# One decoder step on one core: the expert rows of the last layer gathered in two parts, the last expert's rows placed by a one-hot product

## The chip, the cores and the metric

The kernel runs on one core of one Trainium2 chip. The metric is the device time of one execution in microseconds (us). A core has TensorE for matrix products, VectorE and ScalarE for element-wise work, GpSimd and SyncE; each has its own queue of instructions, and semaphores order them against one another. Transfers run on DMA engines that all queues share.

## The reference

One inference step of a two-layer decoder trunk for 256 prompt tokens and 32 sample tokens (8 sequences of 4), model width 1024, all in float32. Layer 0 has an RG-LRU mixer, attention into 256 memory tokens and a dense feed-forward; layer 1 has a Mamba-2 SSD mixer, the same attention, and a layer of eight experts of which each token takes two. A final RMSNorm follows. The change is in the expert layer and the norm behind it:

```python
def moe_swiglu(h, w_router, w1, w3, w2):
    logits = (h @ w_router).astype(jnp.float32)
    top_vals, top_idx = lax.top_k(logits, TOP_K)
    gates = jax.nn.softmax(top_vals, axis=-1)
    dense_gate = jnp.sum(jax.nn.one_hot(top_idx, N_EXPERTS, dtype=jnp.float32) * gates[..., None], axis=-2)
    ...
    for ex in range(1, N_EXPERTS):
        out = out + dense_gate[..., ex:ex + 1] * swiglu(h, w1[ex], w3[ex], w2[ex])
    return out
```

An expert's inner width is 3584; its three matrices hold 44 MB. The step then is x += moe(RMSNorm(x)) and y = RMSNorm(x).

## The kernel before

Weights come from memory in chunks of 128 x 1024 floats (512 KB). SyncE's queue issues each load as soon as one of 7 raw buffers is free. ScalarE copies a chunk to its high part (`w_hi`, L1114), VectorE subtracts to get the low part (`w_lo`, L1778), and TensorE makes each product as three (high x high, low x high, high x low: L1890, L1891, L1892). Seven high and low buffers stand between them. `ahead(n)` on ScalarE and on VectorE makes the parts up to chunk n before the next other instruction of that engine.

The tokens are held three tiles high: TOK is 128, 128 and 32 rows. The router gives each token two experts and a place (`pos`) in each expert's block of 128 slots. `own_rows` computes the two row numbers of each token (`row_i`); GpSimd scatters the tokens' normed rows to `x_rows` in memory, block e + 1 for expert e. Slots past 128 go to later blocks, which only the second pass, `experts(1)` under `If(over > P)`, computes. With this input it is not run; every engine takes the branch around it.

`experts(0)` runs eight experts: for each, 7 groups f of 8 up chunks (gate and up product), a silu on ScalarE (`sil`), the gate product on VectorE (`ge`, L1819), a turn on TensorE (transposes, L2390) and the high and low halves of the result; then 28 down chunks into two PSUM banks (5 and 6). The output of an expert (`ye`) is copied from PSUM by ScalarE at the start of the next one and stored by GpSimd in block e + 1 of `y_rows`. The first expert's rows don't come from memory but from a one-hot product with `sel0`. Six of its chunks are halved in advance (NPRE); VectorE's further small work is put between its weight halves there, one function after each: `own_rows`, `normed_rows` three times, `gate_weights`.

After the last expert: ScalarE copies `ye` (L1165), GpSimd stores it (L2588), waits for it, reads the highest count of slots (`overflow`), branches, and `bring_back` gathers two rows for each token (six indirect DMAs, L2595). VectorE adds them with their gate weights to `x_tok` (L1841), ScalarE squares and sums each token tile (L1175) and takes the root (L1178), VectorE takes the reciprocal and the last product (L1849, L1850), and ScalarE's queue stores three tiles (L1182).

## Time and profile before

| | |
|---|---|
| median of 3 runs | 1918.74 us (1916.78 to 1923.05) |
| the profiled execution, its own time | 1923.44 us |
| its span, first to last instruction | 1921.9 us |
| TensorE busy, matmuls | 1833.9 us (95%) |
| VectorE busy | 1470.5 us (77%) |
| ScalarE busy | 1226.0 us (64%) |
| GpSimd busy | 188.4 us (10%) |
| granted TensorE clock, mean | 0.981 |

The busy times are sums over the span; matmuls are pipelined, so a busy TensorE is not one at its peak. The granted clock is the share of full speed (2.4 GHz) that the chip gave TensorE. "Idle before" with a releaser is how long the engine had stood when the instruction began, and whose end let it go.

### The profile page before, as it was taken

To read this page: it belongs to the slowest core of one execution; us is meant where nothing else is said; L and a number is where in the kernel's file an instruction comes from. 1 tells how busy PE (TensorE), PEld (TensorE's weight loads), DVE (VectorE), ACT (ScalarE), POOL (GpSimd) and SP (SyncE) were. 2 spreads that over 40 slices of the span, in tenths; PEclk is the share of its full clock that TensorE was granted. 3 is DMA by queue.
4 is the path that set the end of the run, shared out by engine and by line. 5 is a ranking of instruction groups with operands and counts; after the bars stand their busy time and mean duration, and the time that the engine had idled before them with its cause. 6 is when DMAs were issued, how large, how long until landed. Compare 5 with 4: busy or idle time off the path is not lost.

```text
span 1921.9 us, 31974 instructions
## 1 busy us (share of the span) xinstructions
PE 1833.9 (95%) x10932; PEld 1579.7 (82%) x10932; DVE 1470.5 (77%) x1789; ACT 1226.0 (64%) x1595; POOL 188.4 (10%) x226
## 2 busy tenths in 40 slices
PE   7999989999899998989999999999999999999993
PEld 7998889999799777978788888888888888888882
DVE  7698456663597568536898888888988899888894
ACT  6685254443575255325787878878788787887872
POOL 3021120001134411201200000000000000000001
PEclk9999999999899999998999999999999999999997
DMA  8647869654443931765899999999999999999993
GB/s 301 232 140 267 317 239 387 237 166 148 154 138 127 332 136 47 275 252 226 314 390 380 367 363 382 360 386 363 372 382 357 366 389 367 384 356 373 374 368 118
DMA packets 151252, 558.90 MB, mean 291 GB/s; under 512 B 16512, under 2 KB 16512, under 8 KB 149840
## 3 DMA queue, kind: packets, MB, share of 16 engines
q1 hardware_dynamic: 139392, 508.71, 71.5%
q10 hardware_dynamic: 6976, 28.97, 3.7%
q0 software_dynamic: 4752, 19.65, 2.8%
q8 instruction: 59, 0.97, 0.2%
q14 instruction: 73, 0.60, 0.1%
HBM read 520.74 MB, written 36.52 MB: 290 GB/s over the span
## 4 chain that ended last, share of the span: by engine, by line
PE 80%; issue 7%; DVE 6%; DMA 3%; ACT 2%; POOL 1%; POOLq 0%; SPq 0%; DVEq 0%; ACTq 0%
PE ps L1890 24%; PE ps L1891 24%; PE ps L1892 23%; DVE w_lo L1196 1%; PE ps L2219 1%; PE ps L2390 1%; DMA raw<-in_experts 1%; PE ps L1989 1%; PE ps L2020 1%; DMA raw<-in_stream 1%; DVE w_lo L1778 1%; DMA y_rows<-ye 1%; PE ps L2011 0%; PE ps L2036 0%; POOL rt L2436 0%
## 5 line engine op out<-in xcount | busy, mean ns | idle before, releaser
L1778 DVE TENSOR_TENSOR w_lo<-raw,w_hi 128x1024 fp32r<-128x1024 f32 x666 | 786.2, 1221 | 49.0 <-ACT w_hi L1114 45.4
L1114 ACT ACTIVATE w_hi<-raw 128x1024 fp32r<-128x1024 f32 x666 | 701.7, 1061 | 166.0 <-PE ps L1892 134.1
L1890 PE MATMUL ps<-w_hi,xe_hi 128*128 128x512 f32 x896 | 359.0, 401 | 1.1 <-DVE xe_lo L1223 0.9
L1892 PE MATMUL ps<-w_hi,xe_lo 128*128 128x512 f32 x896 | 354.4, 396 | 0.0
L1891 PE MATMUL ps<-w_lo,xe_hi 128*128 128x512 f32 x896 | 354.3, 395 | 0.0
L762 ACT ACTIVATE w_hi<-raw 128x1024 fp32r<-128x1024 f32 x212 | 221.0, 1051 | 161.3 <-PE ps L1892 99.0
L1196 DVE TENSOR_TENSOR w_lo<-raw,w_hi 128x1024 fp32r<-128x1024 f32 x212 | 264.6, 1256 | 69.7 <-ACT w_hi L762 68.7
L1890 PE MATMUL ps<-h_hi,w_hi 128*128 128x288 f32 x928 | 277.5, 299 | 7.6 <-DVE h_lo L1223 4.2
L1891 PE MATMUL ps<-h_lo,w_hi 128*128 128x288 f32 x928 | 275.8, 297 | 0.0
L1892 PE MATMUL ps<-h_hi,w_lo 128*128 128x288 f32 x928 | 275.4, 297 | 0.0
L1890 PEld LDWEIGHTS ps<-w_hi,xe_hi 128*128 128x128 f32 x896 | 168.6, 188 | 40.7 <-DVE w_lo L1778 1.5
L1892 PEld LDWEIGHTS ps<-w_hi,xe_lo 128*128 128x128 f32 x896 | 168.6, 188 | 40.7
L1891 PEld LDWEIGHTS ps<-w_lo,xe_hi 128*128 128x128 f32 x896 | 168.7, 188 | 38.1
L1890 PEld LDWEIGHTS ps<-h_hi,w_hi 128*128 128x128 f32 x928 | 176.2, 190 | 16.0 <-issue 14.7
L1890 PE MATMUL ps<-w_hi,gt_hi 128*128 128x512 f32 x448 | 178.8, 399 | 0.0
L1892 PE MATMUL ps<-w_hi,gt_lo 128*128 128x512 f32 x448 | 177.3, 396 | 0.0
L1891 PE MATMUL ps<-w_lo,gt_hi 128*128 128x512 f32 x448 | 177.3, 396 | 0.0
L1891 PEld LDWEIGHTS ps<-h_lo,w_hi 128*128 128x128 f32 x928 | 176.5, 190 | 0.2
L1892 PEld LDWEIGHTS ps<-h_hi,w_lo 128*128 128x128 f32 x928 | 176.2, 190 | 0.0
L1892 PEld LDWEIGHTS ps<-w_hi,gt_lo 128*128 128x128 f32 x448 | 84.4, 188 | 20.2
L1891 PEld LDWEIGHTS ps<-w_lo,gt_hi 128*128 128x128 f32 x448 | 84.4, 188 | 19.4
L1890 PEld LDWEIGHTS ps<-w_hi,gt_hi 128*128 128x128 f32 x448 | 84.4, 188 | 19.4
(430 smaller groups left out, 2520.3 us busy)
## 6 DMA issues: line engine op xcount, KB each, us to landing
raw<-in_experts SPq DMA_DIRECT2D x672, 512.0 KB, 5.5
raw<-in_stream SPq DMA_DIRECT2D x253, 512.0 KB, 4.8
rest<-in_stream SPq DMA_DIRECT2D x28, 512.0 KB, 7.3
x_rows<-zeros ACTq DMA_DIRECT2D x1, 13824.0 KB, 60.3
out_ssd_s<-s_new ACTq DMA_DIRECT2D x16, 512.0 KB, 7.1
y_rows<-ye POOLq DMA_DIRECT2D x9, 512.0 KB, 7.0
home<-in_stream SPq DMA_DIRECT2D x8, 512.0 KB, 8.9
xs<-x_rows POOLq DMA_DIRECT2D x8, 512.0 KB, 4.9
```

What stands on the lines that cost most here:

```text
L762: act.activation(w_hi[:, o % HL, :], landing_place(k), ACT.Copy).then_inc(hi_done, 1)
L1114: act.activation(w_hi[:, (NSPLIT + p) % HL, :], raw[:, slot, :], ACT.Copy) \
L1196: dve.tensor_tensor(w_lo[:, o % HL, :], landing_place(k), w_hi[:, o % HL, :].bitcast(F32), ALU.subtract).then_inc(lo_done, 1)
L1778: dve.tensor_tensor(w_lo[:, (NSPLIT + p) % HL, :], raw[:, (NRING + p) % RAW, :], w_hi[:, (NSPLIT + p) % HL, :].bitcast(F32), ALU.subtract) \
L1890: pe.matmul(out, l_hi, r_hi, start=start, stop=False)
L1891: pe.matmul(out, l_hi, r_lo, start=False, stop=False)
L1892: return pe.matmul(out, l_lo, r_hi, start=False, stop=stop)
L1989: a = pe.matmul(out[:, tt * NMEM:(tt + 1) * NMEM], q[:, j, tt * P:(tt + 1) * P], kt[:, j, :], start=(dd == 0), stop=(dd == 1))
L2020: a = pe.matmul(out, vt[:, m, j * P:(j + 1) * P], prt[:, m, j // 2, :], start=(m == 0), stop=(m == 1))
L2219: a = pe.matmul(out[:, j * n:(j + 1) * n], adt_s[half][0:n, tt, 4 * hb + j:4 * hb + j + 1].broadcast_to([n, n]), tri_r[:, :], start=(j == ...
L2390: a = pe.transpose(ps[:, 4, k * P:(k + 1) * P], ge[:, f % 2, k * P:(k + 1) * P], ident)
```

## The change

The gathers are made in two parts. Rows of experts 0 to 6 in the first pass are gathered by GpSimd as soon as expert 6's rows are stored, while the last expert runs; a token whose row isn't among them is given row 255 and weight 0 (`parts`, `known`, `row_part`, `g_part`). They land in three new places (`made`) and VectorE adds them (`add_rows`) behind its last weight half. The last expert's output is no longer stored: ScalarE and VectorE make its high and low halves (`ye_hi`, `ye_lo`), TensorE multiplies them by a one-hot matrix (`sel_t`, made from `sel7` before the first expert), and VectorE adds six halves of token tiles from PSUM with the weight `g7`. Rows of the second pass are gathered inside the `If`. GpSimd's `Else` goes. Before the first expert, the two logits' difference moves from ahead of the experts to the place after VectorE's first weight half, and its exponential on ScalarE to just ahead of the first silu. A load of the root's table is put behind ScalarE's last weight copy.

```diff
--- before.py
+++ after.py
+        sel_t = at("sel_t", [NT], F32R, tail)
+        ye_hi = at("ye_hi", [D], F32R, o_g)
+        ye_lo = at("ye_lo", [D], F32R, o_g + 4096)
+        made_0 = at("made_0", [3, D], F32, S[3])
+        made_1 = at("made_1", [2, D], F32, S[0])
+        made_2 = at("made_2", [D], F32, S[3] + 69632)
+        made = [[made_0[:, m, :] for m in range(3)], [made_1[:, 0, :], made_1[:, 1, :], made_2[:, :]]]
+        known = [at(f"known{i}", [2, 3], F32, o_r + 3104 + 32 * i) for i in range(2)]
...
+
+        LAST_EARLY, FIRST_LATE = NE * P - 0.5, FIRST_BLOCK[1] * P - 0.5
+        UNKNOWN = 2.0 * P - 1
+        Y_DONE = KD + GROUPS
+        HALVES_SUMMED = 6
+        HALVES = [(0, 0), (1, 0), (0, 1), (1, 1), (2, 0), (2, 1)]
+        HALF_BANK = {(0, 0): 0, (0, 1): 1, (1, 0): 2, (1, 1): 3, (2, 0): 4, (2, 1): 7}
...
@@ -1123,10 +1146,10 @@
 
                 rows_hi(0)
                 if c == 0:
-                    act.wait_ge(xp_done, 1)
-                    act.activation(v12[:, 3, :], v12[:, 2, :], ACT.Exp).then_inc(xpe_done, 1)
-
-                def expert(e, done):
+                    act.wait_ge(full, ALL_FULL + 4)
+                    act.activation(sel_t[:, :], ps[:, 4, 0:NT], ACT.Copy).then_inc(x_tok_done, 1)
+
+                def expert(e, done, between=False):
...
                         ahead(8 * f + 4 + HL - 1)
+                        if between and f == 0:
+                            act.wait_ge(xp_done, 1)
+                            act.activation(v12[:, 3, :], v12[:, 2, :], ACT.Exp).then_inc(xpe_done, 1)
                         act.wait_ge(s.used, e * CPE + 8 * f + 4 + HL)
                         act.wait_ge(s.g, e * FB + f + 1)
                         act.activation(sil[:, f % 2, :], ps[:, f % 2, :], ACT.Silu).then_inc(s.silu, 1)
@@ -1157,21 +1183,28 @@
                     ahead(CPE)
...
                 if c == 0:
-                    expert(0, NPRE)
+                    expert(0, NPRE, True)
...
-                act.wait_ge(s.used, nv * CPE + HL)
-                act.wait_ge(s.y_free, nv + 1)
-                act.activation(ye[:, :], ps[:, 5:7, :], ACT.Copy).then_inc(s.ye, 1)
...
 
             experts(0)
             over = overflow(act)
+            act.activation(unread[:, :], eps[:, 0:1], ACT.Sqrt)
+            act.wait_ge(PASSES[0].used, NE * CPE + HL)
+            for half in range(2):
+                act.activation(ye_hi[:, half * 512:half * 512 + 512], ps[:, 5 + half, :], ACT.Copy) \
+                    .then_inc(yh_done, 1)
             with act.If(over > P):
...
-                act.wait_ge(sum_done, m + 1)
+                act.wait_ge(sum_done, (4, 4, 6)[m])
                 act.activation(y_rows[0:n, 2 * m, :], x_tok[0:n, m, :], ACT.Square,
                                accum_out=ss[0:n, m:m + 1]).then_inc(ss_done, 1)
...
             link(dve.tensor_reduce(cmax[:, :], b, AX.X, ALU.max))
             dve.engine_nop().then_inc(dve_freed, 1)
-            dve.tensor_tensor(cmp1[:, :, 0, :], m1[:, :, :], lg[:, :, :], ALU.mult)
-            link(dve.tensor_tensor(cmp1[:, :, 1, :], m2[:, :, :], lg[:, :, :], ALU.mult))
-            dve.tensor_reduce(v12[:, 0, :], cmp1[:, :, 0, :], AX.X, ALU.add)
-            link(dve.tensor_reduce(v12[:, 1, :], cmp1[:, :, 1, :], AX.X, ALU.add))
-            link(dve.tensor_tensor(v12[:, 2, :], v12[:, 1, :], v12[:, 0, :], ALU.subtract))
-            dve.tensor_tensor(v12[:, 2, :], v12[:, 2, :], rs_tok[:, :], ALU.mult).then_inc(xp_done, 1)
+            for m, (_, n) in enumerate(TOK):
+                dve.scalar_tensor_tensor(sel7[0:n, m, :], par("iota")[0:n, :], pos[0:n, m, NE - 1:NE],
...
                                          g_ffn_row[:, first:last], ALU.mult, ALU.mult).then_inc(dve_freed, 1)
+
+            def two_logits():
+                dve.tensor_tensor(cmp1[:, :, 0, :], m1[:, :, :], lg[:, :, :], ALU.mult)
+                link(dve.tensor_tensor(cmp1[:, :, 1, :], m2[:, :, :], lg[:, :, :], ALU.mult))
+                dve.tensor_reduce(v12[:, 0, :], cmp1[:, :, 0, :], AX.X, ALU.add)
+                link(dve.tensor_reduce(v12[:, 1, :], cmp1[:, :, 1, :], AX.X, ALU.add))
+                link(dve.tensor_tensor(v12[:, 2, :], v12[:, 1, :], v12[:, 0, :], ALU.subtract))
...
                 link(dve.reciprocal(g12[:, 0, :], v12[:, 0, :]))
-                dve.tensor_tensor(g12[:, 1, :], g12[:, 0, :], v12[:, 3, :], ALU.mult)
+                link(dve.tensor_tensor(g12[:, 1, :], g12[:, 0, :], v12[:, 3, :], ALU.mult))
+
+            def parts():
+                dve.tensor_tensor(g7_parts[:, 0, :], m1[:, :, NE - 1], g12[:, 0, :], ALU.mult)
+                link(dve.tensor_tensor(g7_parts[:, 1, :], m2[:, :, NE - 1], g12[:, 1, :], ALU.mult))
+                dve.tensor_tensor(g7[:, :], g7_parts[:, 0, :], g7_parts[:, 1, :], ALU.add)
+                dve.tensor_scalar(known[0][:, :, :], own_row[:, :, :], LAST_EARLY, None, ALU.is_lt)
+                link(dve.tensor_scalar(known[1][:, :, :], own_row[:, :, :], FIRST_LATE, None, ALU.is_gt))
+                for i in range(2):
+                    dve.tensor_tensor(g_part[i][:, :, :], g12[:, :, :], known[i][:, :, :], ALU.mult)
+                    link(dve.scalar_tensor_tensor(row_f[i][:, :, :], own_row[:, :, :], -UNKNOWN, known[i][:, :, :],
+                                                  ALU.add, ALU.mult))
+                    dve.tensor_scalar(row_part[i][:, :, :], row_f[i][:, :, :], UNKNOWN, None, ALU.add) \
+                        .then_inc(row_done, 1)
+
+            def add_rows(i, done):
+                for m, (_, n) in enumerate(TOK):
+                    dve.wait_ge(rows_back[m], 32 * (i + 1))
+                    for k in range(2):
+                        dve.scalar_tensor_tensor(x_tok[0:n, m, :], made[k][m][0:n, :], g_part[i][0:n, k, m:m + 1],
+                                                 x_tok[0:n, m, :], ALU.mult, ALU.add).then_inc(done, 1)
+                        first = HALVES_SUMMED if i else 0
+                        dve.wait_ge(done, first + 2 * m + k + 1)
...
 
                 if c == 0:
                     dve.wait_ge(act_freed, FREED[KEY["ht", 5]][1])
-                    expert(0, NPRE, [own_rows] + [lambda m=m: normed_rows(m) for m in range(3)] + [gate_weights])
+                    expert(0, NPRE, [two_logits, own_rows] + [lambda m=m: normed_rows(m) for m in range(3)]
+                           + [gate_weights, parts])
                 with dve.Fori(1 - c, nv) as e:
                     expert(e, 0)
...
             experts(0)
             over = overflow(dve)
+            add_rows(0, early_done)
+            for half in range(2):
+                cols = slice(half * 512, half * 512 + 512)
+                dve.wait_ge(yh_done, Y_DONE + half + 1)
+                lo_half(ye_lo[:, cols], ps[:, 5 + half, :], ye_hi[:, cols], yl_done)
+            for i, (m, half) in enumerate(HALVES):
+                n, cols = TOK[m][1], slice(half * 512, half * 512 + 512)
+                dve.wait_ge(full, ALL_FULL + 4 + i + 1)
+                dve.scalar_tensor_tensor(x_tok[0:n, m, cols], ps[0:n, HALF_BANK[m, half], :], g7[0:n, m:m + 1],
+                                         x_tok[0:n, m, cols], ALU.mult, ALU.add).then_inc(sum_done, 1)
             with dve.If(over > P):
                 experts(1)
+                add_rows(1, sum_done)
                 dve.nop()
-            for m, (_, n) in enumerate(TOK):
-                dve.wait_ge(rows_back[m], 32)
-                for k in range(2):
-                    a = dve.scalar_tensor_tensor(x_tok[0:n, m, :], y_rows[0:n, 2 * m + k, :], g12[0:n, k, m:m + 1],
-                                                 x_tok[0:n, m, :], ALU.mult, ALU.add)
-                    if k == 0:
-                        link(a)
-                a.then_inc(sum_done, 1)
...
@@ -2367,6 +2432,10 @@
                     rows_of(5, 8)
                     for b in (2, 3, 4):
                         settled(b)
+                    pe.wait_ge(sel_done, 9)
+                    for m, (c0, n) in enumerate(TOK):
+                        a = pe.transpose(ps[:, 4, c0:c0 + n], sel7[0:n, m, :], ident[0:n, 0:n])
+                    a.then_inc(full, 1)
...
@@ -2414,11 +2483,19 @@
 
             experts(0)
             over = overflow(pe)
+            pe.wait_ge(x_tok_done, 1)
+            pe.wait_ge(PASSES[0].xl, 2 * (VIRTUAL[0][1] + 1))
+            for m, half in HALVES:
+                c0, n = TOK[m]
+                cols = slice(half * 512, half * 512 + 512)
+                pe.wait_ge(yl_done, Y_DONE + half + 1)
+                out = ps[0:n, HALF_BANK[m, half], :]
+                pe.matmul(out, sel_t[:, c0:c0 + n], ye_hi[:, cols], start=True, stop=False)
+                pe.matmul(out, sel_t[:, c0:c0 + n], ye_lo[:, cols], start=False, stop=True).then_inc(full, 1)
             with pe.If(over > P):
...
-            pe.wait_ge(PASSES[0].xl, 2 * (VIRTUAL[0][1] + 1))
...
                     pool.sem_inc(s.y_free, 1)
-                pool.wait_ge(s.ye, nv + 1)
...
-                pool.wait_ge(s.y_out, 16 * (nv + 1))
-
-            def bring_back(blocks):
-                made = t["y_rows"][0:blocks, :, :].rearrange("v p d -> (v p) d")
...
+
+            def bring_back(i, blocks):
+                rows = t["y_rows"][0:blocks, :, :].rearrange("v p d -> (v p) d")
                 for m, (_, n) in enumerate(TOK):
                     for k in range(2):
-                        pool.indirect_dma_start(y_rows[0:n, 2 * m + k, :], None, made,
-                                                bass.IndirectOffsetOnAxis(row_i[0:n, k, m:m + 1], 0)) \
+                        pool.indirect_dma_start(made[k][m][0:n, :], None, rows,
+                                                bass.IndirectOffsetOnAxis(row_part[i][0:n, k, m:m + 1], 0)) \
                             .then_inc(rows_back[m], 16)
 
             experts(0)
+            pool.wait_ge(row_done, 3)
+            bring_back(0, NE)
             over = overflow(pool)
             with pool.If(over > P):
                 experts(1)
-                bring_back(ROWS_BLOCKS - 1)
-                pool.nop()
-            with pool.Else():
-                bring_back(FIRST_BLOCK[1] - 1)
+                pool.wait_ge(sum_done, 6)
+                bring_back(1, ROWS_BLOCKS - 1)
                 pool.nop()
             pool.nop()
```

## Rows read from the trace of the kernel before

**Rows 1.** Windows of busy time (PE, PEld, DVE, ACT, POOL); then clock, DMA share, GB/s.

```profile
1200.00:1500.00 300.00, 300.00 (x1336) 242.94 (x1335) 267.83 (x250) 238.66 (x251) 2.15 (x4) 1.00 0.99 370
...
1895.00:1900.00 5.00, 0.00 (x0) 0.00 (x0) 0.00 (x0) 0.00 (x0) 1.49 (x2) 0.72 0.20 56
```

**Rows 2.** The page's group of the high-part copies: busy, mean ns, idle, releaser.

```profile
L1114 ACT ACTIVATE w_hi<-raw 128x1024 fp32r<-128x1024 f32 x666 | 701.7, 1061 | 166.0 <-PE ps L1892 134.1
```

**Rows 3.** TensorE timeline: the last matmul.

```profile
1891.44 0.40 PE L1892 MATMUL ps<-w_hi,gt_lo 128*128 128x512 f32 x1
```

**Rows 4.** The chain that ended last, tail: start us, us, what.

```profile
1893.19 2.89 DMA y_rows<-ye
...
1896.98 1.23 issue
...
1902.01 8.12 DMA y_rows<-y_rows,row_i
```

**Rows 5.** The gathers in the view of tile y_rows: duration ns min/median/max, first and last start.

```profile
L2595 POOL DMA_INDIRECT y_rows<-y_rows,row_i x6: 855/938/982, 1898.2 to 1904.4; - x6
...
L2584 POOL DMA_DIRECT2D y_rows<-ye x1: 536/536/536, 1772.1 to 1772.1; - x1
```

**Rows 6.** ScalarE timeline, tail: start us, us, engine, line, op, tiles.

```profile
1891.88 1.02 ACT L1165 ACTIVATE ye<-ps 128x1024 f32<-128x1024 f32 x1 [8.74 <-PE ps L1892]
...
1912.80 1.06 ACT L1175 ACTIVATE y_rows<-x_tok 128x1024 f32<-128x1024 f32 x1 [2.65 <-DVE x_tok L1841]
...
1913.98 0.29 ACT L1178 ACTIVATE rms<-ss,small 128x1 f32<-128x1 f32 x1
```

**Rows 7.** VectorE timeline, tail.

```profile
1883.17 1.23 DVE L1778 TENSOR_TENSOR w_lo<-raw,w_hi 128x1024 fp32r<-128x1024 f32 x1 [0.17 <-ACT w_hi L1114]
...
1910.16 5.10 DVE L1841 SCALAR_TENSOR_TENSOR x_tok<-y_rows,g,x_tok 128x1024 f32<-128x1024 f32 x4 [2.80 <-DMA y_rows<-y_rows,row_i]
...
1917.96 0.14 DVE L1849 RECIPROCAL inv<-rms 32x1 f32<-32x1 f32 x1
1918.14 1.27 DVE L1850 SCALAR_TENSOR_TENSOR y_rows<-x_tok,inv,g_row 32x1024 f32<-32x1024 f32 x1
```

**Rows 8.** VectorE timeline, from the router to the first expert.

```profile
914.13 1.32 DVE L1223 TENSOR_TENSOR xe_lo<-ps,xe_hi 128x512 fp32r<-128x512 f32 x2 [0.64 <-ACT xe_hi L1121]
...
919.35 0.17 DVE L1748 TENSOR_TENSOR row<-pos,small 128x24 f32<-128x24 f32 x1
...
920.86 1.21 DVE L1778 TENSOR_TENSOR w_lo<-raw,w_hi 128x1024 fp32r<-128x1024 f32 x1
...
932.87 0.68 DVE L1819 TENSOR_TENSOR ge<-sil,ps 128x512 f32<-128x512 f32 x1
```

**Rows 9.** ScalarE timeline, the same stretch.

```profile
913.50 1.23 ACT L1121 ACTIVATE xe_hi<-ps 128x512 fp32r<-128x512 f32 x2 [9.09 <-PE ps L2328]
914.75 1.28 ACT L1127 ACT_TABLE_LOAD   x1
```

**Rows 10.** TensorE timeline, first expert: the matmuls that waited.

```profile
914.96 0.49 PE L1890 MATMUL ps<-w_hi,xe_hi 128*128 128x512 f32 x1 [0.86 <-DVE xe_lo L1223]
...
933.60 0.66 PE L2390 MATMUL ps<-small,ge 128*128 128x128 f32 x4 [1.20 <-DVE ge L1819]
```

**Rows 11.** TensorE timeline, later in the first expert.

```profile
959.28 0.66 PE L2390 MATMUL ps<-small,ge 128*128 128x128 f32 x4 [0.95 <-DVE ge L1819]
```

**Rows 12.** Windows, as in rows 1: start of the first and of the last expert.

```profile
935.00:945.00 10.00, 10.00 (x44) 8.03 (x43) 8.21 (x8) 7.05 (x8) 1.56 (x3) 1.00 1.03 415
1780.00:1795.00 15.00, 15.00 (x68) 12.13 (x67) 13.36 (x13) 11.91 (x13) 0.00 (x0) 1.00 1.02 401
```

**Rows 13.** VectorE timeline, last expert: its second gate product.

```profile
1794.41 0.68 DVE L1819 TENSOR_TENSOR ge<-sil,ps 128x512 f32<-128x512 f32 x1
```

**Rows 14.** TensorE timeline, last expert: the turn that reads it.

```profile
1798.57 0.60 PE L2390 MATMUL ps<-small,ge 128*128 128x128 f32 x4
```

**Rows 15.** DMA issues at the last expert's start: count, KB each, median us to landing.

```profile
raw<-in_experts SPq DMA_DIRECT2D x23, 512.0 KB, 5.8
```

33 lines of the change are left out of this document (28 added, 5 removed).

## The prediction

> **What bounds the kernel now.** I read the windows of busy time first. In the steady expert stage TensorE is busy in the whole stretch at a granted clock of 1.00, with 1336 matmuls in 300 us, 0.225 us each [rows 1]; an expert has 84 chunks of 6 matmuls and 36 turns, 540 in all, so 121 us, or 1.44 us a chunk. The DMA engines are almost as full (share 0.99, 370 GB/s). Which of the two sets the pace is read from the page's group of high-part copies: most of ScalarE's waiting, 134.1 of 166.0 us, is for TensorE to give a weight buffer back [rows 2]. So the experts are bound by TensorE, with a thin reserve on the DMA side. Anything that leaves TensorE fed costs nothing there.
>
> After the last matmul, at 1891.44 + 0.40 = 1891.84 [rows 3], TensorE does nothing; 30.1 us remain to the end of the span, 1921.9. The chain of waits shows what fills them: the store of the last expert's rows to memory, 2.89 us, the pause behind GpSimd's branch, 1.23 us, and a gather that lands after 8.12 us [rows 4]. The six gathers are issued between 1898.2 and 1904.4 [rows 5]. Then come, per token tile, ScalarE's square, accumulator read and root (1912.80 to 1913.98 + 0.29, so 1.47 us) [rows 6], and VectorE's six adds at 5.10 / 4 = 1.28 us and three last products [rows 7].
>
> **The change in the tail.** The store, the branch on GpSimd, and all six gathers leave the chain. VectorE's last weight half ends at 1883.17 + 1.23 = 1884.40 [rows 7], and ScalarE stands idle 8.74 us before its last copy [rows 6]. Into VectorE's gap go the six adds of gathered rows: 6 x 1.28 us and a handover each, 7.8 us, from 1884.4 to 1892.2. They cover 7.4 us of TensorE's last chunks almost exactly, so what sticks out, 0.4 us, is covered by ScalarE's first copy below. The root table load on ScalarE moves into its idle time and costs nothing. Then, from the last matmul:
>
> ScalarE copies the two halves of the last expert's output. Two 512-column copies took 1.23 us at the start [rows 9], so they are done at 1892.5 and 1893.1. VectorE makes the two low halves (two took 1.32 us [rows 8]): at 1893.2 and 1893.9. TensorE's one-hot products are two matmuls of 512 columns for each of six halves, about 0.45 us a half at the pace of [rows 1], less than VectorE's 0.68 us for a 512-column product read from PSUM [rows 13]; I take 0.70 for its multiply-add. The first product is ready at about 1894.0, and six sums end at 1894.0 + 4.2 = 1898.2. ScalarE may start the first tile after the fourth, at 1896.8, and ends the three at 1898.3, 1899.8 and 1901.2. VectorE now passes its own branch between the sums and the last products. In the profile of before no engine but GpSimd waits behind one, for 1.23 us [rows 4]. [...] Each is a reciprocal and a product, 1.45 us from 1917.96 to 1919.41 [rows 7]: 1903.4. From the last product's end to the end of the span before took 1921.9 - 1919.4 = 2.5 us, so 1905.9. The tail falls from 30.1 to 14.1 us: 16.0 us less.
>
> The granted clock stays full for a while after TensorE stops and averages 0.72 from 1895 to 1900 [rows 1], while TensorE has run nothing since 1891.84. The first one-hot product comes 1.5 us after the last expert matmul, so I expect it at 2.4 GHz. If it ran at the 1.2 GHz level, a half would take 0.9 us in place of 0.70, 1.2 us more in all.
>
> [...]
>
> **The change at the start of the experts.** Before the first expert, three selections of the last expert's slots (128 columns each) replace six small instructions; I count the two as equal, at under 1 us each. Three transposes follow on TensorE, about 0.45 us, but its first expert matmul waited 0.86 us for VectorE anyway [rows 10]. ScalarE loses a table load of 1.28 us here [rows 9] and gains a copy of 288 columns, so its first weight copy starts about 0.95 us earlier; the load comes back a few chunks later.
>
> VectorE gets more to do among its weight halves. Ten small instructions took 919.35 to 920.86, 1.51 us [rows 8], so 0.15 us each. The two logits (6, moved) cost 0.9 us and the split of rows and weights (11, new) 1.6 us: 2.5 us, less 0.95 us of earlier start, so VectorE's first gate product, at 932.87 before [rows 8], comes 1.5 us later. TensorE had already waited 1.20 us for it [rows 10]. So it stands 1.5 us longer there.
>
> Is that paid at the end? From 935 to 945 the DMA share is 1.03 at 415 GB/s [rows 12], because the rows of x_rows go out and the weight queue is behind. TensorE is then stopped again by late weights, and as late as 959.28 it stood 0.95 us for a gate product [rows 11]. If the DMA engines set that moment, the 1.5 us are swallowed. I charge 0.3 us (bounds 0 and 2.5, the latter if nothing is swallowed and ScalarE's gain is lost). GpSimd's scatter starts about 1 us later with 100 us to spare.
>
> **The gathers in the last expert.** GpSimd is behind no one: it issues the store of expert 6's rows at 1772.1 [rows 5] and, when they have landed, six gathers from about 1779. They move 2 x 288 rows of 4 KB, 2.36 MB, as before, but now beside the weights. From 1780 to 1795 the DMA engines are full, 401 GB/s [rows 12]. At 415 GB/s the gathers take 5.7 us from the weight stream. The reserve: a chunk lands 5.8 us after its issue [rows 15]; a raw buffer comes round after 7 chunks of 1.44 us, 10.1 us, less 1.06 us for its copy [rows 2] and 1.23 us for its low half [rows 7], so some 2.0 us are spare. The gate product of 1794.41 ends at 1795.09 [rows 13] and TensorE reads it at 1798.57 [rows 14]: 3.5 us more. Together 5.5 us against 5.7. I charge 0.3 us; bounds 0 and 6.5, the latter if the gathers hold the engines for the 12 us that they took in the tail, from 1898.2 to about 1910.1 [rows 4, 5]. By 1891 a lag of this size is made up, since the stream runs at 415 GB/s where 370 is needed.
>
> [...]
>
> **Sum.** -16.0 + 0.3 + 0.3 = -15.4 us: the span goes from 1921.9 to 1906.5. The profiled execution lasted 1923.44 us, 4.7 above the median of 1918.74, within the spread of the runs. Off the median: 1903.3 us.
>
> **Rivals.**
> A, the forecast. For it: each tail term has its row, and the two gaps that hide the adds are in the trace. Chance 0.62; own range 1900.5 to 1906.
> B, the late first gate product is not swallowed: TensorE keeps 1.5 to 2.5 us of delay. For it: TensorE waited at exactly this point [rows 10]. Against it: DMA was full behind it [rows 12]. 1904.5 to 1906; 0.13.
> C, the gathers starve the weight stream: TensorE stands 1 to 6.5 us in the last expert. For it: the share of 1.02 there [rows 12]. 1904 to 1909.5; 0.12.
> D, the tail is longer by a slow code fetch behind VectorE's branch and half-clock products: 3 us, 1906; 0.08.
> E, slower than before: the gathers of single rows, some 72 of which (one in eight of 576) all name one placeholder row, run so slowly beside the weights that they hold the DMA engines for over 5.5 + 15.7 = 21.2 us, plus what the measurement can tell. The place is from 1779 on. At 28 us TensorE stands 22.5 us and the time is 1925.5. Against it: in the tail the six took 12 us at most. 0.03.
> F, the rows come too late or the hand-overs of the tail cost as much as the chain they replace, so that it does not do what it says: 1917; 0.02.
>
> Run to run the kernel differs by 0.3%, 5.8 us, so a smaller change can't be told from none. A, B, D and most of C lie beyond it: faster 0.92; same 0.05 (F and the far end of C); slower 0.03. The range takes A, B and most of C and D with the spread of a median, some 2 us: 1900 to 1908.
>
> **What would show it.** In the profile after: no DMA between ScalarE's last copies and the output stores; six adds on VectorE from 1884 on that end within 0.5 us of the last matmul; twelve matmuls of 512 columns about 1.5 us after it at a spacing near 0.23 us; span end about 14 us after the last expert matmul. The wait of TensorE at the first gate product should read 2.7 us in place of 1.20, and the one near 959 should shrink or vanish. In the last expert, ScalarE should wait for weights between 1785 and 1800, and TensorE hardly at all. Wrong would be: adds that wait for gathers, a TensorE gap of over 1 us near 1798, or over 2 us between VectorE's last sum and its next instruction.

## The result, and the profile after

| | before | after |
|---|---|---|
| median | 1926.84 us (20 runs, 1916.78 to 1939.93) | 1912.8 us (20 runs, 1906.0 to 1922.7) |
| ratio, 95% interval | 1 | 0.9934 [0.9915, 0.9954] |
| the profiled execution: time, span | 1923.44, 1921.9 us | 1909.54, 1908.0 us |
| first expert matmul | 914.96 | 911.12 |
| from there to the end of the last expert's last matmul ("stage") | 976.88 | 981.65 |
| from there to the end of the span ("tail") | 30.06 | 15.23 |

The change makes the kernel faster, by 0.0066 x 1926.84 = 12.7 us (8.9 to 16.4). The forecast was 15.4 us faster, which lies inside; the absolute time, 1903.3 us with a range to 1908, was missed. The span's 13.9 us are -14.83 in the tail, +4.77 in the stage and -3.84 ahead of the first expert. This last part grows in steps long before any changed instruction: at 569 us of the kernel before, ScalarE's high-part copies already come 4.2 us earlier in the kernel after. So what the profiles lay to the change is 14.83 - 4.77 = 10.1 us.

ScalarE's timeline of the kernel after, in the tail (answers to [rows 6]):

```profile
1884.09 1.28 ACT L1196 ACT_TABLE_LOAD   x1
...
1892.81 1.08 ACT L1199 ACTIVATE ye_hi<-ps 128x512 fp32r<-128x512 f32 x2 [7.22 <-PE ps L1958]
1895.29 1.28 ACT L1208 ACT_TABLE_LOAD   x1 [1.39 <-issue]
1897.85 1.06 ACT L1208 ACTIVATE y_rows<-x_tok 128x1024 f32<-128x1024 f32 x1 [1.28 <-DVE x_tok L1906]
...
1899.01 1.28 ACT L1211 ACT_TABLE_LOAD   x1
1900.31 0.29 ACT L1211 ACTIVATE rms<-ss,small 128x1 f32<-128x1 f32 x1
...
1903.05 2.29 ACTq L1215 DMA_DIRECT2D out_x<-y_rows  x3
```

VectorE's, in the same stretch (answers to [rows 7]):

```profile
1885.25 7.86 DVE L1828 SCALAR_TENSOR_TENSOR x_tok<-made,g_part,x_tok 128x1024 f32<-128x1024 f32 x6
1893.51 1.29 DVE L1256 TENSOR_TENSOR ye_lo<-ps,ye_hi 128x512 fp32r<-128x512 f32 x2 [0.40 <-ACT ye_hi L1199]
1895.09 4.03 DVE L1906 SCALAR_TENSOR_TENSOR x_tok<-ps,g,x_tok 128x512 f32<-128x512 f32 x6 [0.29 <-PE ps L2494]
1900.71 0.16 DVE L1915 RECIPROCAL inv<-rms 128x1 f32<-128x1 f32 x1 [1.59 <-ACT rms L1211]
...
1903.68 1.27 DVE L1916 SCALAR_TENSOR_TENSOR y_rows<-x_tok,inv,g_row 32x1024 f32<-32x1024 f32 x1
```

And TensorE's: the last expert matmul, the first and the last of the twelve one-hot products:

```profile
1892.37 0.40 PE L1958 MATMUL ps<-w_hi,gt_lo 128*128 128x512 f32 x1
1894.34 0.47 PE L2493 MATMUL ps<-ye_hi,sel_t 128*128 128x512 f32 x1 [1.57 <-DVE ye_lo L1256]
...
1896.96 0.40 PE L2494 MATMUL ps<-ye_lo,sel_t 128*32 128x512 f32 x1
```

Up to the last sum the tail is the one forecast: the six adds lie under TensorE's last chunks and end at 1893.11, nothing comes from memory, the products run at 0.23 us, and the sums end at 1895.09 + 4.03 = 1899.12, 6.35 us behind the last matmul (forecast 6.36). Behind that the rows show what the forecast had not: ScalarE loads tables three times, although the first load was put there to make the others needless. Two come again behind the branch, the last between the first tile's square and its root.

In the last expert, TensorE's timeline (the turn of [rows 14], then the matmuls behind it):

```profile
1798.03 1.12 PE L2459 MATMUL ps<-small,ge 128*128 128x128 f32 x4 [2.64 <-DVE ge L1881]
...
1799.80 0.63 PE L1958 MATMUL ps<-w_hi,xe_lo 128*128 128x512 f32 x1
1800.22 0.63 PE L1956 MATMUL ps<-w_hi,xe_hi 128*128 128x512 f32 x1
```

Windows, columns as in [rows 1], and the DMA issues from 1768 to 1800, as in [rows 15]:

```profile
1780.00:1795.00 15.00, 15.00 (x69) 12.05 (x67) 9.27 (x9) 7.33 (x8) 5.18 (x4) 1.00 1.03 381
1795.00:1810.00 15.00, 12.36 (x50) 9.73 (x49) 13.10 (x13) 12.97 (x14) 0.00 (x0) 0.89 1.03 406
1798.00:1801.00 3.00, 2.97 (x9) 2.57 (x10) 3.00 (x3) 2.56 (x3) 0.00 (x0) 0.50 1.03 410
```

```profile
raw<-in_experts SPq DMA_DIRECT2D x18, 512.0 KB, 9.2
made<-y_rows,row_part POOLq DMA_INDIRECT x6, 10.8
```

The DMA engines are full at about the same rate as before, but some of it is now the gathers': VectorE and ScalarE get through 9 and 8 instructions in 15 us where 13 and 13 stood in [rows 12], a weight chunk lands 9.2 us after its issue in place of 5.8, and at the second turn TensorE stands 2.64 us. Then it runs for 3 us at a granted clock of 0.50, its matmuls 0.43 us apart in place of 0.23. From its first turn to the end of its last matmul the last expert takes 109.2 us where it took 104.9.

Two readings say how late the weights were. The chunk that the second gate product waits for was issued at 1781.66 and landed at 1794.96; in the kernel before the same chunk went from 1784.34 to 1790.00. The DMA issues from 1781.5 to 1782 of the kernel after, then from 1784 to 1784.5 of the kernel before:

```profile
raw<-in_experts SPq DMA_DIRECT2D x1, 512.0 KB, 13.3
```

```profile
raw<-in_experts SPq DMA_DIRECT2D x1, 512.0 KB, 5.7
```

From 1780 to 1790 of the kernel after the gathers (queue 0) have nearly as much of the engines as the weights (queue 1); columns are packets, MB and share. And from 1792 to 1796, while the last gathers land, full engines move only 298 GB/s (411 from 1788 to 1792 in the kernel before):

```profile
q1 hardware_dynamic: 642, 2.33, 57.9%
q0 software_dynamic: 481, 1.77, 44.4%
```

```profile
1792.00:1796.00 4.00, 3.39 (x15) 2.40 (x13) 1.22 (x1) 1.16 (x2) 0.00 (x0) 1.00 1.03 298
```

Counted from the last expert's first turn (1783.59 after, 1786.92 before), the chunk landed 8.3 us late, its gate product ended 6.2 us late and the turn began 2.8 us late. VectorE's timeline of the kernel after has this gate product:

```profile
1797.29 0.68 DVE L1881 TENSOR_TENSOR ge<-sil,ps 128x512 f32<-128x512 f32 x1
```

The other 0.5 us of the 4.77 lie in the first expert (88.1 us to its last turn before, 88.6 after), whose first turn waits 2.69 us as forecast (2.7):

```profile
930.88 1.11 PE L2459 MATMUL ps<-small,ge 128*128 128x128 f32 x4 [2.69 <-DVE ge L1881]
```

**Which numbers are compared below.** Executions of one and the same kernel start their experts either at 911 to 915 us or at 921 to 925 us (last section), and the medians carry that as well. So the effects of a few microseconds are read in the profiles, from the first expert matmul on. There they repeat: the kernel after, run once more (next section), had a stage of 981.49 and a tail of 15.15 us, 0.16 and 0.08 off.

### The profile page after: what moved, and what is told of

The parts are those of the page before. It is cut to its first block, busy times and chain, and to the rows that moved or that the text cites. A ratio compares the mean times of both kernels' runs of the same rounds, so it can differ in the third digit from the quotient of the medians.

```text
span 1908.0 us, 32033 instructions
## 1 busy us (share of the span) xinstructions
PE 1835.7 (96%) x10947; PEld 1579.2 (83%) x10947; DVE 1479.0 (78%) x1811; ACT 1229.5 (64%) x1600; POOL 188.9 (10%) x225
## 4 chain that ended last, share of the span: by engine, by line
PE 84%; DVE 8%; DMA 3%; ACT 3%; issue 1%; POOL 1%; SPq 0%; DVEq 0%; ACTq 0%; POOLq 0%
PE ps L1956 25%; PE ps L1957 25%; PE ps L1958 25%; DMA raw<-in_experts 2%; DVE w_lo L1229 1%; PE ps L2459 1%; DVE w_lo L1839 1%; DMA raw<-in_stream 1%; PE ps L2285 1%; PE ps L2055 1%; PE ps L2086 1%; PE ps L2077 0%; PE ps L2102 0%; POOL rt L2513 0%; PE ps L2257 0%
## 5 line engine op out<-in xcount | busy, mean ns | idle before, releaser
L1956 PEld LDWEIGHTS ps<-h_hi,w_hi 128*128 128x128 f32 x928 | 175.0, 189 | 16.4 <-issue 14.7
```

The costliest lines, as they stand in the source:

```text
L1956: pe.matmul(out, l_hi, r_hi, start=start, stop=False)
```

## The experiments

Edits are against the kernel after. "Stage" and "tail" are as in the first table.

**The kernel after again**, no edit.

> The changed kernel again, as the measure for the others on this chip. From the first expert's first matmul to the last expert's last one the first profile of it has 981.6 us against 976.9 before, and behind that a tail of 15.2 against 30.1 us. If these differences belong to the change they repeat within 1 us: expert stage 981 to 982.5 us, with TensorE pauses of about 2.6 us at the first expert's first gate product and at the last expert's second. If they are chance of one execution, the expert stage comes back near 977. The 3.8 us by which the first expert started earlier lie ahead of all changed code: they should not repeat. Time against before: ratio 0.993 to 0.995.

Median 1919.98 of 12, ratio to before 0.9958 [0.9931, 0.9984]. Pauses of 2.69 and 2.65 us, stage 981.49, tail 15.15. The first expert began at 912.16, early again, against the expectation. But here too the lead over the kernel before had grown to 3.3 us by 569 us, in unchanged code, so the change doesn't explain it.

**The gathers spread over the last expert**, one every 11 chunks:

```diff
+                        if i == 0:
+                            pool.wait_ge(PASSES[0].used, (NE - 1) * CPE + HL + 10 + 11 * (2 * m + k))
                         pool.indirect_dma_start(made[k][m][0:n, :], None, rows,
```

> The six gathers are issued 11 chunks (15.8 us) apart, from the last expert's chunk 10 on. Theory 1, the burst of gathers starves the weight stream, which is behind anyway at an expert's start, and the pause drops the clock: the pause of 2.6 us and the half-clock stretch after it vanish, expert stage 4.2 us shorter than the changed kernel's, 977.4 us, time 0.2% less. Rival, the gathers of scattered rows are slow by themselves or disturb GpSimd and VectorE wherever they run: each gather now costs TensorE a little, in sum the same 4 us. Tail unchanged at 15.2 us in both.

Median 1915.68 of 12, ratio 0.9938 [0.9908, 0.9969]. The pause and the half clock are gone, and the stage is 977.52, 4.0 less than in the repeat. The windows that held them, of this kernel:

```profile
1790.00:1805.00 15.00, 15.00 (x68) 12.06 (x68) 14.03 (x14) 12.30 (x13) 1.79 (x1) 1.00 1.03 410
1805.00:1820.00 15.00, 15.00 (x70) 12.17 (x69) 13.88 (x14) 12.03 (x14) 0.96 (x1) 1.00 1.03 409
```

The DMA share is the same 1.03; only the bunching is away. So the six gathers together, not their bytes over the expert, cost the 4 us: the chunk of the second gate product now lands 1.5 us late in place of 8.3.

**The burst in the middle of the last expert**, one wait ahead of `bring_back(0, NE)`:

```diff
+            pool.wait_ge(PASSES[0].used, (NE - 1) * CPE + HL + 40)
             bring_back(0, NE)
```

> The six gathers in one burst as in the changed kernel, but issued after the last expert's chunk 40. Theory 1a, what starves the weights is the burst on top of the backlog that every expert's start leaves: at chunk 40 the weight stream has its full reserve, 5.5 us against 5.7 us of gathers, and TensorE pauses for less than 1 us with the clock full, stage 977.5 to 978.5 us. Theory 1b, the burst alone is enough wherever it falls: a pause of over 2 us with a half-clock stretch, stage 981 us. Tail 15.2 us in both.

One run, 1910.3 us, stage 982.16. The stop has gone with the burst, to the seventh and last turn, and it is longer:

```profile
1854.22 1.11 PE L2459 MATMUL ps<-small,ge 128*128 128x128 f32 x4 [3.47 <-DVE ge L1881]
```

The burst is enough by itself; a backlog from an expert's start isn't needed. The seventh turn is a tight place: in the kernel before it begins 0.67 us behind the end of its gate product, the second one 3.5 us.

**The gathers made twice**, the second six behind the first (GpSimd waits for the first to land, VectorE for both):

```diff
             bring_back(0, NE)
+            for m in range(3):
+                pool.wait_ge(rows_back[m], 32)
...
+                                            bass.IndirectOffsetOnAxis(row_part[0][0:n, k, m:m + 1], 0)) \
+                        .then_inc(again, 16)
```

> The burst of gathers at the last expert's start is made twice, the same rows to the same places; nothing else changes. If the pause is what the gathers take from the weight stream beyond its reserve, the second burst has no reserve left and costs its whole 5.7 us in TensorE pauses, plus further half-clock stretches: stage 987 to 990 us against 981.5. If the pause came from a single event at the expert's start, and not from the bytes, the stage stays within 1.5 us of 981.5.

One run, 1912.28 us, stage 983.54: 2.05 more than the repeat, where neither theory had put it. TensorE's waits in the last expert's first half:

```profile
1809.66 0.66 PE L2461 MATMUL ps<-small,ge 128*128 128x128 f32 x4 [2.00 <-DVE ge L1882]
1817.88 0.50 PE L1958 MATMUL ps<-w_hi,xe_hi 128*128 128x512 f32 x1 [1.97 <-DVE w_lo L1840]
```

The first burst alone stopped nothing here, and so one burst has no fixed price. The traces show what becomes of it. For the turn at which TensorE stopped, the table has how late the weight chunk landed that its gate product waits for, how late the gate product ended and how late the turn began, in us, against the kernel before and counted from the last expert's first turn. The half clock's share is one minus the granted clock, summed over its stretch.

| kernel | turn | chunk | gate product | turn begins | pause | half clock takes | whole last expert |
|---|---|---|---|---|---|---|---|
| after; again | 2 | 8.3; 8.3 | 6.2; 6.2 | 2.8; 2.8 | 2.64; 2.65 | 1.71; 1.71 | 4.3; 4.4 |
| VectorE's branch earlier (below) | 2 | 7.6 | 5.6 | 2.1 | 1.97 | 1.71 | 3.7 |
| root load behind the branch (below) | 2 | 7.1 | 5.0 | 1.6 | 1.40 | 0 | 1.6 |
| logits ahead again (below) | 2 | 6.7 | 4.6 | 1.2 | 1.06 | 0 | 1.3 |
| small work later (below) | 2 | 6.5 | 4.4 | 1.0 | 0.85 | 0 | 1.1 |
| load behind, no branches (below) | 3 | 6.1 | 4.6 | 1.2 | 0.94 | 0 | 1.3 |
| gathers twice | 3 | 7.8 | 5.6 | 2.2 | 2.00 | 0 | (two pauses) 6.4 |
| burst in the middle | 7 | 5.5 | 4.2 | 3.6 | 3.47 | 1.71 | 5.0 |

At the second turn each kernel loses 2.1 us of the delay between chunk and gate product and 3.4 us between gate product and turn. So a reserve of 5.5 us is there in full, and what a burst costs is the chunk's delay beyond it. At the seventh turn the reserve is 1.9 us, which is why the smallest delay has the longest pause. The first burst of this kernel made the chunk of the second gate product 4.6 us late, less than the reserve. Why one and the same burst makes a chunk 6.5 us late in one execution and 8.3 in another stays open; in the two with 8.3 the chunk had been issued 0.65 and 1.29 us late already, in the others 0.55 at most.

**Root table load behind the branch.** The small root activation moves from ahead of `If` to behind it:

```diff
             over = overflow(act)
-            act.activation(unread[:, :], eps[:, 0:1], ACT.Sqrt)
...
                 act.wait_ge(sum_done, 12)
                 act.nop()
+            act.activation(unread[:, :], eps[:, 0:1], ACT.Sqrt)
```

> The small root that loads ScalarE's table comes behind the branch around the second pass, no longer ahead of it. Theory 1, the table loaded ahead is lost at the point where the two ways meet, and the changed kernel pays for two further loads, one of them (1.28 us, between the first square and its root) in the chain: now one load falls in ScalarE's idle time, and the tail is 1.2 us shorter, 13.9 to 14.1 us. Rival, VectorE's own branch or its fetch holds the last products: the tail shrinks by less than 0.6 us. Expert stage as the changed kernel's.

Median 1918.44 of 12, ratio 0.9949 [0.9919, 0.998]. One load in place of three, in idle time, and ScalarE's first root is done at 1906.87 + 0.29 = 1907.16; yet VectorE's reciprocal starts only at 1908.40 (timelines of ScalarE and VectorE):

```profile
1903.31 1.28 ACT L1204 ACT_TABLE_LOAD   x1 [1.58 <-issue]
...
1906.87 0.29 ACT L1211 ACTIVATE rms<-ss,small 128x1 f32<-128x1 f32 x1
...
1908.40 0.16 DVE L1915 RECIPROCAL inv<-rms 128x1 f32<-128x1 f32 x1 [1.45 <-issue]
```

Tail 14.49, 0.66 under the repeat; 13.9 to 14.1 was expected. The sums had ended at 1906.95, so VectorE stood 1.45 us, for 1.24 of them with its input ready. The next kernel shows that this is the branch.

**No second pass and no branches**, on top of the last kernel, on every engine:

```diff
-            with dve.If(over > P):
-                experts(1)
-                add_rows(1, sum_done)
-                dve.nop()
```

> As e3_table, and the second pass with its branches is left out on all engines (with this input it is never run; the kernel would be short of rows for an expert with over 128 tokens). If VectorE's 1.45 us between the last sum and the first reciprocal are the branch's fetch, they vanish: first reciprocal within 0.1 us of the root, tail 13.2 to 13.4 us against 14.5. If it is something else that VectorE waits for, the tail stays at 14.5. Stage 979 to 981.5 us.

One run, 1906.58 us, stage 978.35. The sums end at 1897.45, and the reciprocal waits for the root alone:

```profile
1897.76 0.16 DVE L1904 RECIPROCAL inv<-rms 128x1 f32<-128x1 f32 x1 [0.31 <-ACT rms L1204]
```

So the pause is the branch's, and the DMA queues show one instruction packet just ahead of it. First the kernel with the branch, from 1906.45 to 1906.6, then the one without, from 1879 to 1905 (its output stores and nothing else):

```profile
q14 instruction: 1, 0.01, 12.8%
```

```profile
q10 hardware_dynamic: 336, 1.18, 12.2%
```

The packet starts at 1906.50, while VectorE's last sum still runs, and takes 0.3 us; the reciprocal follows 1.90 us behind its start. In the two later kernels with this branch (the last two below) it starts at 1897.82 and 1896.21, and the reciprocals follow 1.92 us behind. What fills the rest of the 1.9 us is not shown, and the trace doesn't name the engine that a packet is for; that it is VectorE's is read from this fixed distance.

The pause fell from 1.45 to 0.31 us, 1.14 less, but the tail only to 13.90, by 0.6; 13.2 to 13.4 was expected. Where the rest went is the end of the chain. DMA issues in the last microseconds, of the kernel after (ScalarE's own queue first, at 1903.05) and then of the kernel with the load behind the branch; columns as in [rows 15]:

```profile
out_x<-y_rows ACTq DMA_DIRECT2D x2, 512.0 KB, 3.1
out_x<-y_rows ACTq DMA_DIRECT2D x1, 128.0 KB, 2.5
```

```profile
out_x<-y_rows ACTq DMA_DIRECT2D x2, 512.0 KB, 2.7
out_x<-y_rows ACTq DMA_DIRECT2D x1, 128.0 KB, 2.0
```

The stores are issued by ScalarE, which makes the third tile's square and root first. In the kernel after, the first product ends at 1902.19 and its store goes at 1903.05, 0.86 us late; the stores then lie closer together in full DMA engines (399 GB/s from 1904 to 1906), and the small one, the last, lands 2.5 us after its issue. In the kernel with the load behind the branch, VectorE is so late that ScalarE is free when the first product ends (1909.88; store at 1909.92), and the last store lands after 2.0. Without branches the reciprocal follows the root at once again, the first store is 0.86 us late again (1899.24; 1900.10), and the 0.5 us are back: 1.14 less 0.54 is the 0.6. That the stores' overlap makes the 0.5 us is read from these rows; no run moved the stores alone.

Each tail, in us behind its last expert matmul:

| kernel | sums end | first reciprocal | last product ends | span ends |
|---|---|---|---|---|
| forecast | 6.36 | 7.2 | 11.6 | 14.1 |
| after | 6.35 | 7.94 | 12.18 | 15.23 |
| load behind the branch | 6.34 | 7.79 | 12.04 | 14.49 |
| and gathers spread (below) | 6.34 | 7.60 | 11.84 | 14.27 |
| load behind, no branches | 6.35 | 6.66 | 10.90 | 13.90 |
| branch ahead of the low halves | 9.57 | 9.69 | 13.93 | 16.94 |

**VectorE's branch earlier.** The low halves and the six sums stand in both arms of VectorE's branch (`If` and a new `Else`), so that it is taken behind the adds; the root load is behind ScalarE's branch.

```diff
             add_rows(0, early_done)
+            def last_rows():
...
             with dve.If(over > P):
+                last_rows()
                 experts(1)
...
+            with dve.Else():
+                last_rows()
+                dve.nop()
```

> As e3_table, and VectorE takes its branch around the second pass in its gap, ahead of the low halves of the last expert's rows (the halves and sums stand in both ways of the branch). In e3_table VectorE stood 1.45 us between its last sum and the first reciprocal, though the root was there 1.2 us earlier. If that is the branch's fetch, it is now hidden: first reciprocal within 0.1 us of the root, tail 13.4 us against 14.5. If VectorE waited there for something else, the tail stays at 14.5. Stage 979 to 981.5 us.

One run, 1921.08 us, tail 16.94, against the expectation. The pause is longer there and on the path (VectorE, then TensorE and VectorE again):

```profile
1905.82 1.29 DVE L1256 TENSOR_TENSOR ye_lo<-ps,ye_hi 128x512 fp32r<-128x512 f32 x2 [2.93 <-issue]
1906.65 0.47 PE L2500 MATMUL ps<-ye_hi,sel_t 128*128 128x512 f32 x1 [4.10 <-DVE ye_lo L1256]
1907.39 4.74 DVE L1908 SCALAR_TENSOR_TENSOR x_tok<-ps,g,x_tok 128x512 f32<-128x512 f32 x6 [0.29 <-PE ps L2501]
```

The adds fill the gap in which it was to hide. VectorE's 2.93 us hold some 0.4 us in which it would have waited for ScalarE's copy anyway. TensorE stood 4.10 us, its products then ran at a granted clock of 0.58 (1907 to 1909), and the six sums took 4.74 us for 4.03. It saves 1.33 us behind the sums (0.12 in place of 1.45), costs 3.22 ahead of them, and the stores wait for ScalarE again, 0.5.

**The small work of the first expert later.** The logits behind the first gate product, gate weights and `parts` behind the fourth, the exponential ahead of the third silu:

```diff
-                        if between and f == 0:
+                        if between and f == 2:
...
-                    expert(0, NPRE, [two_logits, own_rows] + [... normed_rows ...] + [gate_weights, parts])
+                    expert(0, NPRE, [own_rows] + [... normed_rows ...], {0: [two_logits], 3: [gate_weights, parts]})
```

> VectorE's two logits come after the first expert's first gate product, the gate weights and the split of the rows after its fourth, and ScalarE's exponential moves to the third silu. Theory 1, the 2.5 us of small work ahead of the first gate product are what TensorE waits for: the pause of 2.69 us shrinks to about 0.3 us or nothing, the clock stays full there. Part of it comes back as later pauses for late weights if the DMA engines set the pace until about 960: expert stage 1 to 2.5 us shorter than the changed kernel's. Rival, the pause is swallowed whole, as the prediction had it: the stage stays as long within 0.5 us, with other pauses between 940 and 960.

Median 1919.08 of 12, ratio 0.9957 [0.9929, 0.9985]. The pause only moved (TensorE's timeline):

```profile
954.36 0.66 PE L2461 MATMUL ps<-small,ge 128*128 128x128 f32 x4 [0.66 <-DVE ge L1881]
966.51 0.80 PE L1958 MATMUL ps<-w_hi,xe_hi 128*128 128x512 f32 x1 [3.10 <-DVE w_lo L1839]
```

The second follows on two table loads of ScalarE, at 959.76 and 961.28, now in the midst of weight copies. The first expert took 90.9 us to its last turn, 2.3 more than in the kernel after. The stage was only 0.8 under the repeat's: 3.3 us less in the last expert, where this execution's burst cost a pause of 0.85 us, and 2.5 us more in the first.

**Everything small behind gate products**, the exponential ahead of the seventh silu, gathers spread:

```diff
-                    expert(0, NPRE, [two_logits, own_rows] + [... normed_rows ...] + [gate_weights, parts])
+                    expert(0, NPRE, [], {0: [own_rows], 1: [lambda: normed_rows(0)], 2: [lambda: normed_rows(1)],
+                                         3: [lambda: normed_rows(2)], 4: [two_logits], 6: [gate_weights, parts]})
```

> As e1_spread, and all of VectorE's small work of the first expert moves behind its gate products: the row numbers after the first, the three tiles of normed rows after the second to fourth, the two logits after the fifth, gate weights and split after the seventh; ScalarE's exponential stands ahead of the seventh silu. So the scatter is spread too. If VectorE's work ahead of the first gate product and the scatter's burst are the whole cause of the pauses in the first expert, none is left, the clock is full throughout, and the stage is 973.5 to 974.5 us (e1_spread 977.5 less 2.7 us of pause and about 1.3 us of half clock, and some 0.7 us back). If ScalarE's three table loads there are enough to hold it up, a pause of over 1 us remains. Tail 15.2 us.

One run, 1919.94 us, stage 981.37. Pauses of 0.37 and 0.94 us, and behind two table loads (1001.37, 1002.88) this:

```profile
1012.12 1.12 PE L2461 MATMUL ps<-small,ge 128*128 128x128 f32 x4 [4.20 <-DVE ge L1881]
```

The stage missed the expected 974 by 7 us, and the pair of table loads stands right ahead of the long pause again. Ahead of the first silu, where they were, it shows no such price. The loads were not moved alone, so that they cause it is not shown.

**The logits ahead of the experts again**, as before the change, the exponential too, gate weights and `parts` behind the fourth gate product:

```diff
+                    act.wait_ge(xp_done, 1)
+                    act.activation(v12[:, 3, :], v12[:, 2, :], ACT.Exp).then_inc(xpe_done, 1)
                     act.wait_ge(full, ALL_FULL + 4)
...
-                    expert(0, NPRE, [two_logits, own_rows] + [... normed_rows ...] + [gate_weights, parts])
+                    expert(0, NPRE, [own_rows] + [... normed_rows ...], {3: [gate_weights, parts]})
```

> The two logits and the exponential go back to their place in the kernel before, ahead of the first expert; the three selections and the copy of 288 columns come after them; gate weights and the split of the rows move behind the fourth gate product. So ScalarE reloads no table among the weight copies and VectorE has 0.5 us less than before ahead of the first gate product. Theory, VectorE's added work and the two table loads between weight copies cause the longer pause in the first expert: the pause there is 0.5 to 1.2 us (1.20 before), clock full, later pauses as before (0.5 to 1.7 us in sum); first expert 2 to 3 us shorter than in the changed kernel. With the burst of gathers still in, stage 977.5 to 980 us. If DMA alone set the pace there, the stage would stay at 981.5. Tail 15.2 us.

One run, 1910.22 us, stage 980.77, just over the expected 977.5 to 980. The first pause fell to 0.94 us, and the time came back where the kernel before had its second pause [rows 11]:

```profile
951.96 0.50 PE L1955 MATMUL ps<-w_hi,xe_hi 128*128 128x512 f32 x1 [0.22 <-DVE w_lo L1836]
957.21 0.86 PE L2458 MATMUL ps<-small,ge 128*128 128x128 f32 x4 [2.18 <-DVE ge L1878]
```

The first expert takes 90.7 us, worse than with one pause of 2.69 (88.6). What TensorE doesn't wait at the first turn it waits later.

**The start of the last kernel, the gathers spread, the root load behind the branch**: the edits of three kernels above together.

> The gathers 11 chunks apart, the start as in e12_start, the root's table loaded behind the branch. If the three causes are independent: stage 975.5 to 976.5 us, tail 14.5 us, in sum 16 us less than the kernel before and 6 us less than the changed kernel, ratio to before 0.990 to 0.993. If the spread gathers and the later split only move pauses, the stage is 977.5 us or more.

Median 1907.03 of 8, ratio 0.9909 [0.9876, 0.9941]; first expert 90.5, stage 979.33 where 975.5 to 976.5 was expected for three independent causes, tail 14.28. The later start only moves pauses.

**Spread gathers and late root load alone**, the start as in the kernel after.

> The changed kernel's start of the experts as it is, the gathers 11 chunks apart, the root's table loaded behind the branch. The start is left alone, since every kernel that moved its small work had a longer first expert (90.4 to 90.9 us from the first matmul to the last turn, against 88.3 to 88.6). If the two remaining terms are independent, the stage is 977.2 to 977.6 us and the tail 14.3 to 14.5 us: 15.2 us less than the kernel before, 5 us less than the changed kernel, ratio to before about 0.992. If the spread gathers' last one, issued 27 us before the end, still holds back the end, the stage is over 978 us.

Median 1906.28 of 6, ratio 0.9895 [0.9844, 0.9947], the lowest of all. Stage 977.15, tail 14.27, both as expected: together 991.42, against 1006.94 before (15.5 less) and 996.88 in the kernel after (5.5 less). In the medians the two kernels can't be told apart from the one above; in the profiles 2.2 us of the stage do it.

## Why the prediction was right or wrong

Two things put the time outside the range. By size the first is the step from span to median, 8.1 of the 9.5 us; the mechanism that failed is the price of the gathers. The tail missed by 1.1 us besides.

**The tail's cut, right in kind, 1.1 us short in size** (forecast -16.0, measured -14.8). Store, GpSimd's branch and gathers are off the chain, the adds stick out by 0.4 us and ScalarE's first copy covers them, the products run at a granted clock of 1.00, 0.23 us each, after a pause of 1.57 us, and to the last sum the forecast is off by 0.01 us. Three terms behind it failed.

- "The root table load on ScalarE moves into its idle time and costs nothing." It is loaded there, and behind the branch both tables are loaded again. Up to the first reciprocal this costs only 0.15 us (7.94 against 7.79), since VectorE is not ready much earlier.
- The sum holds 0.7 us for VectorE's branch, ahead of the last products; their start, about 1899.0, is 1903.4 less three times 1.45. This term was my estimate and, against A's "each tail term has its row", no run shows it. With the table out of the way the pause measured 1.45 us, and 0.31 us without any branch, so its exposed part is 1.14 us, near GpSimd's 1.23 [rows 4]. An instruction packet comes just ahead of the pause (at 1906.50 for 0.3 us, in the kernel with the load behind the branch), and ScalarE stands behind its branch too (1.39 and 1.58 us). The packet starts 0.1 to 0.3 us into the last sum, so of the 1.9 us from the packet's start to the reciprocal 0.4 to 0.7 lie under that sum. The 0.7 us were too small by 0.4; GpSimd's 1.23 was the only price in my rows.
- "From the last product's end to the end of the span before took 1921.9 - 1919.4 = 2.5 us." It took 3.05, since the stores wait for ScalarE. My own times had this: the first product at 1900.4, ScalarE's third tile until 1901.2.

Table and branch make the reciprocal 0.8 us late, the stores add 0.5, and the last products are 0.2 faster: 1.1 us.

**The start, right.** The wait at the first turn was 2.69 us (forecast 2.7), the one near 959 vanished, and of the 1.5 us more 0.3 were to be left: 0.2 to 0.6 were, in nine profiles with this start (88.3 to 88.8 us against 88.1), though the pause drew 1.7 us of half clock behind it. That the wait came out to 0.01 us is luck: counted from the first expert matmul, the gate product ended only 1.1 us later, not 1.5, and TensorE was there 0.4 us earlier. All four kernels with less of a first pause had a longer first expert (90.4 to 90.9 us). So a later pause takes its place, and rival B falls; that the DMA engines set this moment is what [rows 12] suggest, and was not shown apart.

**The gathers, wrong; this is rival C.** "Together 5.5 us against 5.7. I charge 0.3 us; bounds 0 and 6.5." The 5.5 us of reserve were right, and both parts of it count: between the chunk's landing and the end of the gate product 2.1 us of delay were lost (forecast 2.0), between gate product and turn 3.4 (3.5). The step that failed is "At 415 GB/s the gathers take 5.7 us from the weight stream": the chunk came 8.3 us late. 5.7 of these are the bytes. Some 1.1 us is what full engines moved less from 1792 to 1796 (298 GB/s for 411), and 0.65 us the chunk's later issue; some 0.8 us stay open. 8.3 - 5.5 = 2.8 us is the delay of the turn, 2.64 of it in one pause. And a pause had a second price that the sum lacked: the clock at half for some 3 us, 1.71 us here. 4.3 us in all, inside C's 1 to 6.5, but beyond the 0.3 of the forecast. C had 0.12. The weights had 57.9% of the engines beside the gathers' 44.4% (1780 to 1790), but the loss did not stay at the 5.7 us of the bytes.

**The absolute time.** "4.7 above the median of 1918.74, within the spread of the runs. Off the median: 1903.3." This step, from span to median, is the one that failed, by more than all the mechanisms: three runs had to stand for a kernel whose executions fall into two groups. Over 20 runs the kernel before has a median of 1926.84, 8.1 us higher than over the three. Of the 9.5 us that the forecast was low, 8.1 are this and 1.4 are the smaller gain (14.0 between the medians, 15.4 forecast).

**Rivals.** A, the forecast's size of gain, lies in the interval: -12.7 [-16.4, -8.9] holds -15.4. That is partly luck, since the profiles, from the first expert matmul on, show 10.1 us (10.3 in the repeat). C happened beside it. Of D a part happened, the pause at VectorE's branch with an instruction packet ahead of it, 1.1 us exposed; its half-clock products did not, save in the kernel whose products came after 4.10 us of rest (granted clock 0.58). E and F did not: the gathers, with placeholder rows and all, landed 10.8 us after issue.

## What to carry to other kernels

Work moved from an exposed tail into a full steady stage is not free because its bytes fit (here it cost 4.3 us of the last expert). Price a burst by how late it makes the next weights (5.5 to 8.3 us here for 5.7 us of bytes) against the reserve up to their use, which differs from turn to turn (5.5 us at the second, 1.9 at the seventh), or spread it. Put a table load behind the last branch ahead of its use (one load of 1.28 us here, three with the load ahead of the branch), and price a taken branch on the critical engine at a whole pause (1.23 to 1.45 us in these kernels on GpSimd and VectorE, 2.93 into an `Else`). If three runs stand for a kernel, ask first whether its executions fall into two groups, and forecast the difference rather than the time.

## What was not expected of the hardware

**Identical code, two times.** The experts begin between 911.1 and 913.4 us in eight profiles (914.96 before) and between 921.7 and 924.9 in five, with none between, though ahead of that point these kernels are the same or differ by under a microsecond of work. Windows in the second layer's mixer (columns as in [rows 1]), of the kernel after:

```profile
680.00:700.00 20.00, 18.82 (x168) 16.39 (x167) 14.48 (x29) 12.07 (x36) 0.00 (x0) 0.96 0.38 133
700.00:720.00 20.00, 20.00 (x183) 18.04 (x182) 11.37 (x19) 11.48 (x31) 3.62 (x1) 1.00 0.01 1
```

And of the kernel with spread gathers:

```profile
680.00:700.00 20.00, 17.74 (x119) 16.28 (x117) 11.93 (x20) 8.94 (x26) 0.00 (x0) 0.69 0.51 181
700.00:720.00 20.00, 19.45 (x104) 14.54 (x100) 7.84 (x18) 5.80 (x16) 0.60 (x1) 0.63 0.00 1
```

In 40 us TensorE gets through 351 matmuls in the one and 223 in the other, where 27 of the 40 us are at a granted clock of 0.50. Both have two longer pauses of TensorE there: 1.68 us at 674.8 and 1.03 at 697.8 in the kernel after, 1.97 at 678.3 and 2.26 at 687.9 in the other. Behind the last the clock stays at 0.50 for 27 us; in all five late profiles such a stretch (24 to 27 us) begins near there, and in none of the early ones one longer than 7 us. The gap of 8 to 14 us is as large as the whole effect of the change, and it makes the medians of the kernel before lie between 1918.7 and 1930.6. What tips an execution one way was not found.

**Pauses and the clock, in the experts.** Behind pauses of TensorE up to 1.40 us in the experts (fifteen over 0.3 us) and of 1.57 us ahead of the one-hot products the granted clock stayed 1.00. With pauses of 1.97 (twice), 2.18, 2.64 to 2.71 and 3.47 us it fell to 0.50 for some 3 us, beginning between 0.6 us ahead of the pause's end and 1.3 us behind it, and took 1.71 us each time. But two pauses as long drew nothing, one of 2.00 and this one of 2.48 us, in the kernel with spread gathers and the later start:

```profile
958.20 0.66 PE L2458 MATMUL ps<-small,ge 128*128 128x128 f32 x4 [2.48 <-DVE ge L1878]
```

With 3.10 and 4.20 us it took 3.4 each. So a stop of 2.6 us cost 4.3, and one of 1.4 cost 1.6.

**A branch into an `Else` arm** took 2.93 us on VectorE in the one kernel that has it, some 2.5 of them exposed; one over an `If` took 1.26 to 1.45 us, 0.9 to 1.1 of them exposed.
